# Routing stage of a two-layer decoder step: four squared distances on GpSimd in every odd group

## Chip, core, metric

One core of one Trainium2 chip runs the whole program. The metric is the device time of one execution in microseconds, as the median of several executions; lower is better.

## What is computed

The reference is one inference step of a two-layer decoder for 256 prompt tokens and 8 sample tokens (264 in all). Each layer has a token mixer (RG-LRU in the first, mLSTM in the second) and then a retrieval of experts, the same in both layers. Cut to the part that matters here:

```
s1, i1 = top_k(first keys, 16); s2, i2 = top_k(second keys, 16)     # per token and head
cand = s1[:, None] + s2[None, :]
top, pos = top_k(cand, 16)                                          # 16 picks per head, 8 heads
idx  = i1 * 128 + i2 at pos                                         # one of 16384 experts
g    = softmax(top)
act  = gelu(x . u[idx])
out  = sum over the 128 picks of a token: g * act * v[idx]
```

The kernel doesn't gather rows of `u` and `v`. It computes `gelu(x . u)` for all 16384 experts, multiplies by a matrix of routing weights that is zero where an expert wasn't picked, and multiplies by all of `v`. The routing weights of one token are a 128 x 128 matrix: row i, column j holds the sum of `g` over the picks with first index i and second index j.

## The kernel before, in words

Each layer's retrieval is `peer(l)`, written once per engine. The queries and key scores come first, then the 128 rows of `u` (a long stretch of matmuls in which VectorE also finds the top 16), then the **routing stage**, then 128 rows of `v`. GpSimd helps in the first 72 rows of `u` by making low parts of the weights (`low_rows`, lines 1233 and 1237), and is then idle until the routing stage.

The routing stage goes over the 264 tokens in 66 groups of four, once per layer. The 128 picks of a token lie on the 128 partitions. For a token, the matrix is a product of two one-hot matrices of 128 picks by 128 keys: `oh_j` (1 where the key is the second index) and `oh_i` (the weight where the key is the first index). Each group of four tokens has one of four buffers of each kind (`s`, the group's number modulo 4). The order of the work is written out by hand for each engine, with semaphores between engines:

- GpSimd, `differences`/`build` (line 1252): key number minus first index for three of the four tokens, one subtraction of 128 x 384 (both inputs broadcast). It may begin when TensorE is done with the group four before (`route_done`).
- ScalarE, `apart` and `weighted` (the helper `func`, line 887): one absolute value over the 384 columns, then for each of the three tokens a Relu of weight minus weight times distance: the weight where the distance is 0, and 0 elsewhere. The absolute value of the next group is issued ahead of the weighted one-hots of this one.
- VectorE, `build` (lines 1606 and 1610): `oh_j` of all four tokens by one compare of 128 x 512 (both inputs in SBUF), and `oh_i` of the fourth token by one fused compare and multiply of 128 x 128. `weigh` (line 1616) multiplies the result in PSUM into `G`, which holds the gelu values; here called the product. In the running loop a group's product is followed by the compare and the one-hot of the group two later.
- TensorE, `route` (the helper `mm`, line 454): waits for all three semaphores of a group and makes four matmuls of 128 x 128 in fp32 into the PSUM bank `s`; each shows as two instructions in the profile.

No DMA is issued in the stage. The weights of the first rows of `v` lie in the ring already.

Of the kernel before, what the change touches and what calls it, by code (L numbers as in the profile page):

```python
# [15 lines left out]
ALU = mybir.AluOpType  # L16
# [6 lines left out]
P = 128  # L23
TILE = 1024
SLOTS = 8
# [56 lines left out]
def decoder_step(nc, stream, cols_d, consts_d, c_d, x_d, lru_h_d, lru_conv_d, ml_conv_d, ml_n_d, gates_d, C_d,  # L82
# [11 lines left out]
    KEYS = P  # L94
# [9 lines left out]
    with ExitStack() as ctx:  # L104
# [3 lines left out]
        def sem(name):  # L108
            return ctx.enter_context(nc.semaphore(name))
# [15 lines left out]
        ident, iota, ones = (consts[:, i * P:(i + 1) * P] for i in range(3))  # L125
# [139 lines left out]
        pickT = scr(1152, 3, TOK)  # L265
        minus_w = scr(0, TOK)
        OH = 4
        BY_ACT = 3
        oh_j = [scr(2048 + i * 1024, 4, KEYS) for i in range(OH)]
        oh_i = [scr(2048 + i * 1024 + 512, 4, KEYS) for i in range(OH)]  # L270

# [96 lines left out]
        pickT_done = [sem(f"pickT_done{l}") for l in range(2)]  # L368
        pickT_ready = [sem(f"pickT_ready{l}") for l in range(2)]
        oh_i_ready = [sem(f"oh_i_ready{l}") for l in range(2)]  # L370
        oh_i_apart = [sem(f"oh_i_apart{l}") for l in range(2)]
        oh_i_abs = [sem(f"oh_i_abs{l}") for l in range(2)]
        oh_i_act_ready = [sem(f"oh_i_act_ready{l}") for l in range(2)]
# [31 lines left out]
            17, 18, 19, 21, 22, 23, 24, 26, 28  # L405

        POOL_ROWS = MIXED[0]
        lo_by_pool = [sem(f"lo_by_pool{l}") for l in range(2)]
        lam_abs = sem("lam_abs")
        ml_conv_stored = sem("ml_conv_stored")  # L410
        npr_ready = sem("npr_ready")
# [2 lines left out]
        GROUPS = TOK // 4  # L414
# [24 lines left out]
        def _(pe):  # L439
# [107 lines left out]
            for k in range(2 * NC):  # L547
# [7 lines left out]
                for i in range(2):  # L555
                    t = 3 * k + 1 + i
# [6 lines left out]
            for g in range(2):  # L563
                for c in range(NC):
                    n = g * NC + c
                    if n >= 6:
                        pe.wait_ge(lgate_act, n - 5)
                    if n == 0:
                        begins(mm(ps[:, 0, NPR:TOK], w_at(n0, 0, 0), xr[:, 0, NPR:TOK]), n0, 0)
                        last = mm(ps[:, 0, 0:NPR], w_at(n0, 0, 0), xr[:, 0, 0:NPR])  # L570
                    else:
                        last = mm(ps[:, n % 6, 0:TOK], w_at(n0, g, c), xr[:, c, :])
# [4 lines left out]
            def peer(l):  # L577
# [12 lines left out]
                n = 0  # L590
                for b, (t0, nb) in enumerate(BLOCKS):
                    for q in range(4):
                        if n >= 4:
                            pe.wait_ge(sc_ready[l], n - 3)
                        for i in range(4):
                            k = 4 * q + i
                            last = mm(ps[0:nb, 4 + n % 4, i * P:(i + 1) * P], pq[:, k, t0:t0 + nb],
                                      w_at(n0, k // 8, k % 8))
# [6 lines left out]
                def u_rows(r, first_row, by_pool=False):  # L605

                    for k in range(SLOTS):
                        row = first_row + k
                        n, j = u_tile_at(l, row)
                        mix = mixed(l, row)  # L610
                        if l == 0 and row == MIXED[1] + 1:
                            ada_part(1, 2 * 11, 5 * NC * NSEQ).then_inc(ada_done, 1)
                        rounds = r * 2 if mix else r
                        if not (isinstance(r, int) and row + SLOTS * r < 4):
                            pe.wait_ge(g_ready[l], r * SLOTS + (row - 3))
                        split_chunk(ps[:, row % 4, 0:TOK], n, j, rounds,
                                    first_half=(lo_by_pool[l], r * (SLOTS // 2) + (k // 2 + 1))
                                    if by_pool and k % 2 == 0 else None)
                        if mix:
                            if k == 0 and not (isinstance(r, int) and r == 0):  # L620
                                ada_part(1, r * 2 + 10, (r - 1) * (NC * NSEQ))
                            ada_tile(n + 1, k, j + 2, rounds)
# [14 lines left out]
                for b, (t0, nb) in enumerate(BLOCKS):  # L637
                    pe.wait_ge(picks_ready[l], b + 1)
                    for i in range(3):
                        last = nc.tensor.transpose(ps[:, 4 + b, i * P:i * P + nb], picks[0:nb, b, i, :],  # L640
                                                   ident[0:nb, 0:nb])
                    last.then_inc(pickT_done[l], 1)

                def route(r, s):


                    pe.wait_ge(oh_i_ready[l], r * OH + (s + 1))
                    pe.wait_ge(oh_i_act_ready[l], r * OH + (s + 1))
                    pe.wait_ge(oh_j_ready[l], r * OH + (s + 1))
                    if not (isinstance(r, int) and r == 0):  # L650
                        pe.wait_ge(routed[l], r * OH + (s + 1 - OH))
                    for i in range(4):
                        last = mm(ps[:, s, i:BANK:4], oh_j[s][:, i, :], oh_i[s][:, i, :])
                    last.then_inc(route_done[l], 1)
# [34 lines left out]
            n = nt = 0  # L689
# [6 lines left out]
            for j in range(3):  # L696
                need(n0, 2 * j)
                for c in range(KM):
# [5 lines left out]
                    if j == 2 or c == 0:  # L704
# [3 lines left out]
                        last = mm(ps[:, 4 + n % 4, 0:NPR], w, tokens(j, c, 0, NPR))  # L708
                    else:
                        last = mm(ps[:, 4 + n % 4, 0:TOK], w, xc[:, c, :])  # L710
# [42 lines left out]
            for hd in range(HEADS):  # L753
# [3 lines left out]
                last = mm(ps[:, 6 + hd // 2, half], pick, mrow[0:HEADS, 0:NPR])  # L757
# [124 lines left out]
        def _(act):  # L882
            def flat(v):
                return v.rearrange("p c t -> p (c t)")
# [90 lines left out]
            def peer(l):  # L975
# [63 lines left out]
                    if until == FREE_ROW:  # L1039
                        act.wait_ge(work_free[l], 1)  # L1040

                def apart(g, s):

                    act.wait_ge(oh_i_apart[l], g + 1)
                    d = flat(oh_i[s][:, 0:BY_ACT, :])
                    func(d, d, ACT.Abs).then_inc(oh_i_abs[l], 1)

                def weighted(g, s):

                    act.wait_ge(oh_i_abs[l], g + 1)  # L1050
                    for i in range(BY_ACT):
                        t = bass.ds(g * 4 + i, 1)
                        last = func(oh_i[s][:, i, :], oh_i[s][:, i, :], ACT.Relu, scale=minus_w[:, t],
                                    bias=pickT[:, 2, t])
                    last.then_inc(oh_i_act_ready[l], 1)
                act.wait_ge(pickT_ready[l], NB + 1)
                apart(0, 0)
                with act.Fori(0, GROUPS // OH) as r:
                    for s in range(OH):
                        apart(r * OH + (s + 1), (s + 1) % OH)  # L1060
                        weighted(r * OH + s, s)
                apart(GROUPS - 1, (GROUPS - 1) % OH)
                weighted(GROUPS - 2, (GROUPS - 2) % OH)
                weighted(GROUPS - 1, (GROUPS - 1) % OH)


                act.wait_ge(route_done[l], GROUPS)
# [143 lines left out]
        def _(pool):  # L1211
# [12 lines left out]
            def low_rows(l):  # L1224

                j0 = HALF[f"u{l}"]
                pool.wait_ge(lo_ready[1], j0 // 2)
                with pool.Fori(0, POOL_ROWS // SLOTS) as r:
                    for k in range(SLOTS):
                        j = j0 + 2 * k + 1  # L1230
                        if k % 2 == 0:
                            pool.wait_ge(hi_ready, r * (2 * SLOTS) + j)
                            nc.gpsimd.tensor_tensor(w_lo[:, (j - 1) % HALVES, :], half_of(FIRST[f"u{l}"] + k, 0),  # L1233
                                                    w_hi[:, (j - 1) % HALVES, :].bitcast(F32), ALU.subtract)\
                                .then_inc(lo_by_pool[l], 1)
                        pool.wait_ge(hi_ready, r * (2 * SLOTS) + (j + 1))
                        nc.gpsimd.tensor_tensor(w_lo[:, j % HALVES, :], half_of(FIRST[f"u{l}"] + k, 1),  # L1237
                                                w_hi[:, j % HALVES, :].bitcast(F32), ALU.subtract)\
                            .then_inc(lo_ready[1], 1)


            def differences(l):

                iota3 = iota.unsqueeze(1).to_broadcast([P, BY_ACT, KEYS])

                def build(r, s):

                    if not (isinstance(r, int) and r == 0):
                        pool.wait_ge(route_done[l], r * OH + (s + 1 - OH))
                    i3 = pickT[:, 0, bass.ds(r * (4 * OH) + 4 * s, BY_ACT)].unsqueeze(2)\  # L1250
                        .to_broadcast([P, BY_ACT, KEYS])
                    nc.gpsimd.tensor_tensor(oh_i[s][:, 0:BY_ACT, :], iota3, i3, ALU.subtract)\  # L1252
                        .then_inc(oh_i_apart[l], 1)
                pool.wait_ge(pickT_ready[l], NB)
                for s in range(OH):
                    build(0, s)
                with pool.Fori(1, GROUPS // OH) as r:
                    for s in range(OH):
                        build(r, s)
                for s in range(GROUPS % OH):  # L1260
                    build(GROUPS // OH, s)
# [52 lines left out]
        def _(dve):  # L1314
# [11 lines left out]
            def flat(v):  # L1326
                return v.rearrange("p c t -> p (c t)")
# [167 lines left out]
            def peer(l):  # L1495
# [107 lines left out]
                def build(g, s):  # L1603

                    j4 = pickT[:, 1, bass.ds(g * 4, 4)].unsqueeze(2).to_broadcast([P, 4, KEYS])
                    tt(oh_j[s], iota.unsqueeze(1).to_broadcast([P, 4, KEYS]), j4, ALU.is_equal)\  # L1606
                        .then_inc(oh_j_ready[l], 1)
                    for i in range(BY_ACT, 4):
                        t = bass.ds(g * 4 + i, 1)
                        last = ts(oh_i[s][:, i, :], iota, pickT[:, 0, t], pickT[:, 2, t], ALU.is_equal, ALU.mult)  # L1610
                    last.then_inc(oh_i_ready[l], 1)

                def weigh(g, s):

# [386 lines left out]
```

## Time and profile before

| what | value |
|---|---|
| median of 3 executions | 2674.71 us |
| range of the three | 2669.74 to 2675.97 us |
| the profiled execution, its own time | 2674.8 us |
| its span (first to last instruction) | 2673.0 us |
| mean granted TensorE clock | 0.964 of full speed |
| first routing stage, from GpSimd's first subtraction to the end of the last product | 741.21 to 850.12 us |
| second routing stage, likewise | 2167.88 to 2276.89 us |

Times in the profile are microseconds from the start of the span; a mean duration of one instruction is in nanoseconds. An engine's instructions overlap a little: the next starts some 0.1 us before the one before has ended, so the time that an instruction costs its engine is the distance from start to start. Granted clock 1.00 is 2.4 GHz for TensorE, 0.50 is 1.2 GHz.

### The profile page before, as it was taken

The page shows a single profiled execution, that of the slowest core. Times are in us where ns is not written, and L with a number is a line of the kernel's source. Part 1 is how long each engine was busy: PE and PEld are TensorE (multiplying, and loading weights), DVE is VectorE, ACT ScalarE, POOL GpSimd, SP SyncE. Part 2 cuts the span into 40 slices and gives each one's busy share as a digit, 9 for nine tenths or more (in the row PEclk, how much of TensorE's full clock was granted, in tenths as well). Part 3 has the DMA queues.
Part 4 walks back from the last instruction along what each step waited for, and adds up shares of the span by engine and source line. Part 5 has one row for each costly group of instructions (what it writes and reads, how often), then busy time and mean ns, then how long its engine had stood idle before and what let it go on. Part 6 is the DMA issues. An engine that isn't in the chain of part 4 may idle for free. (4 is left out here: it accounts for less than half of the span.)

```text
span 2673.0 us, 50731 instructions
## 1 busy us (share of the span) xinstructions
PE 2423.8 (91%) x17628; PEld 2198.3 (82%) x17628; DVE 1799.7 (67%) x3790; ACT 1587.6 (59%) x3060; POOL 511.4 (19%) x508
## 2 busy tenths in 40 slices
PE   6978999999977999998989977899999977999997
PEld 3658999888966999997766534899999976999997
DVE  6855588866698555556447787548885479655555
ACT  5644555576588555555526764455656579555554
POOL 0000566400053000000002331036750035000000
PEclk8989999999999999999998988999999999999999
DMA  6644444577601545453326985444445520445452
GB/s 233 258 129 147 158 157 162 176 260 257 232 14 35 185 175 186 175 186 133 98 80 254 417 312 202 142 153 168 162 163 183 175 76 0 158 175 186 174 187 95
DMA packets 74322, 455.83 MB, mean 171 GB/s; under 512 B 9680, under 2 KB 9888, under 8 KB 27632
## 3 DMA queue, kind: packets, MB, share of 16 engines
q1 hardware_dynamic: 52128, 379.61, 39.7%
q0 software_dynamic: 20336, 73.30, 7.5%
q10 hardware_dynamic: 1760, 1.68, 0.2%
q8 instruction: 55, 0.90, 0.1%
q14 instruction: 43, 0.35, 0.0%
HBM read 415.28 MB, written 39.27 MB: 170 GB/s over the span
## 5 line engine op out<-in xcount | busy, mean ns | idle before, releaser
L887 ACT ACTIVATE w_parts<-ring 128x512 fp32r<-128x512 f32 x1408 | 873.1, 632 | 817.5 <-PE ps L454 784.5
L1334 DVE TENSOR_TENSOR w_parts<-ring,w_parts 128x512 fp32r<-128x512 f32 x1192 | 821.3, 701 | 655.5 <-ACT w_parts L887 647.1
L454 PE MATMUL ps<-h_hi,w_parts 128*128 128x264 f32 x5440 | 1046.3, 290 | 74.0 <-DVE w_parts L1334 42.6
L454 PEld LDWEIGHTS ps<-h_hi,w_parts 128*128 128x128 f32 x5440 | 873.4, 192 | 102.9 <-issue 61.0
L454 PE MATMUL ps<-h_lo,w_parts 128*128 128x264 f32 x2752 | 791.5, 288 | 0.0
L454 PE MATMUL ps<-g_parts,w_parts 128*128 128x264 f32 x6144 | 748.5, 284 | 6.7 <-DVE g_parts L1639 6.7
L454 PEld LDWEIGHTS ps<-g_parts,w_parts 128*128 128x128 f32 x6144 | 748.1, 189 | 7.0 <-issue 7.0
L454 PEld LDWEIGHTS ps<-h_lo,w_parts 128*128 128x128 f32 x2752 | 530.4, 193 | 2.0
L1237 POOL TENSOR_TENSOR w_parts<-ring,w_parts 128x512 fp32r<-128x512 f32 x144 | 209.9, 1460 | 111.5 <-ACT w_parts L887 109.7
L887 ACT ACTIVATE SCR<-SCR 128x128 f32<-128x128 f32 (+3 forms) x540 | 212.8, 483 | 13.8 <-POOL SCR L1252 9.5
L454 PE MATMUL ps<-SCR 128*128 128x128 f32 x1056 | 156.0, 293 | 63.7 <-DVE SCR L1610 45.8
L1252 POOL TENSOR_TENSOR SCR<-consts,SCR 128x384 f32<-128x384 f32 x132 | 113.3, 860 | 500.7 <-DVE SCR L1599 407.6
L454 PEld LDWEIGHTS ps<-SCR 128*128 128x128 f32 x1056 | 132.3, 197 | 87.3 <-issue 70.5
L887 ACT ACTIVATE BIG<-ps 128x264 f32<-128x264 f32 (+5 forms) x454 | 172.2, 387 | 51.1 <-PE ps L454 49.4
L1233 POOL TENSOR_TENSOR w_parts<-ring,w_parts 128x512 fp32r<-128x512 f32 x72 | 103.5, 1437 | 250.3 <-ACT w_parts L887 250.2
L454 PE MATMUL ps<-w_parts,c_parts 128*18 128x512 f32 x384 | 108.8, 410 | 10.8 <-DVE w_parts L1334 9.7
L454 PE MATMUL ps<-SCR,BIG 128*32 128x512 f32 (+1 forms) x192 | 82.0, 568 | 35.6 <-DVE SCR L1769 29.7
L1639 DVE TENSOR_TENSOR g_parts<-BIG,g_parts 128x264 fp32r<-128x264 f32 x256 | 109.1, 426 | 0.0
L1760 DVE SCALAR_TENSOR_TENSOR BIG<-ps,BIG 128x512 f32<-128x512 f32 x128 | 88.0, 744 | 25.0 <-ACT BIG L887 24.4
L887 ACT ACTIVATE g_parts<-BIG 128x264 fp32r (+1 forms) x256 | 104.8, 409 | 0.0
L1606 DVE TENSOR_TENSOR SCR<-consts,SCR 128x512 f32<-128x512 f32 x132 | 102.1, 774 | 0.1
L887 ACT ACTIVATE BIG<-BIG 128x1024 f32<-128x1024 f32 (+4 forms) x90 | 85.7, 978 | 25.4 <-DMA BIG<-in_C 16.6
(194 smaller groups left out, 1724.1 us busy)
## 6 DMA issues: line engine op xcount, KB each, us to landing
ring<-in_stream SPq DMA_DIRECT2D x362, 1024.0 KB, 4.8
BIG<-in_C POOLq DMA_DIRECT2D x64, 512.0 KB, 8.8
out_C_s<-BIG POOLq DMA_DIRECT2D x64, 512.0 KB, 8.3
out_C_p<-SCR POOLq DMA_DIRECT2D x16, 256.0 KB, 8.1
x<-in_x ACTq DMA_DIRECT2D x1, 1056.0 KB, 15.1
out_y<-BIG POOLq DMA_DIRECT2D x1, 1056.0 KB, 4.2
consts<-in_consts ACTq DMA_DIRECT2D x1, 256.0 KB, 10.5
BIG<-in_gates POOLq DMA_DIRECT2D x1, 192.0 KB, 2.6
```

Source lines behind the costliest of these rows:

```text
L454: return nc.tensor.matmul(out, lhsT, rhs, start=start, stop=stop, skip_group_check=shared)
L887: return nc.scalar.activation(to, of, f, **kw_)
L1233: nc.gpsimd.tensor_tensor(w_lo[:, (j - 1) % HALVES, :], half_of(FIRST[f"u{l}"] + k, 0), w_hi[:, (j - 1) % HALVES, :].bitcast(F32), ALU.sub ...
L1237: nc.gpsimd.tensor_tensor(w_lo[:, j % HALVES, :], half_of(FIRST[f"u{l}"] + k, 1), w_hi[:, j % HALVES, :].bitcast(F32), ALU.subtract)\
L1252: nc.gpsimd.tensor_tensor(oh_i[s][:, 0:BY_ACT, :], iota3, i3, ALU.subtract)\
L1334: tt(w_lo[:, j % HALVES, :], half_of(n, half), w_hi[:, j % HALVES, :].bitcast(F32), ALU.subtract).then_inc(lo_ready[half], rows_of)
L1606: tt(oh_j[s], iota.unsqueeze(1).to_broadcast([P, 4, KEYS]), j4, ALU.is_equal)\
L1639: tt(g_lo[:, k % 2, :], BIG[:, bass.ds(r * (SLOTS * TOK) + k * TOK, TOK)], g_hi[:, k % 2, :].bitcast(F32), ALU.subtract).then_inc(g_lo_rea ...
L1760: last = stt(C_i, ps[:, m % 2, :], kw[:, hd * HC + 2 * q + i, b:b + 1], C_i, ALU.mult, ALU.add)
```

## The change

In even groups (s = 0, 2) everything stays as it was. In odd groups (s = 1, 3) GpSimd makes the difference for all four tokens (128 x 512 instead of 128 x 384), waits for its own result, and multiplies it by itself in place; ScalarE leaves out the absolute value and makes four weighted one-hots from the squares instead of three from absolute values (the indices are whole numbers, so a square is 0 or at least 1 like the absolute value); VectorE leaves out the fused compare and multiply. ScalarE's order is written anew: the absolute value of an even group is issued ahead of the weighted one-hots of the odd group before it. The semaphore that TensorE waits on for VectorE's `oh_i` counts even groups only. To have a semaphore free for GpSimd's wait on itself, two counters of the low halves (`lo_by_pool`) become one that counts on through both layers.

```diff
-        BY_ACT = 3
+        BY_ACT = (3, 4)
...
@@ TensorE
-                                    first_half=(lo_by_pool[l], r * (SLOTS // 2) + (k // 2 + 1))
+                                    first_half=(lo_by_pool, r * (SLOTS // 2) + (l * POOL_ROWS // 2 + k // 2 + 1))
...
-                    pe.wait_ge(oh_i_ready[l], r * OH + (s + 1))
+                    if s % 2 == 0:
+                        pe.wait_ge(oh_i_ready[l], r * (OH // 2) + (s // 2 + 1))
...
@@ ScalarE
-                def apart(g, s):
-
-                    act.wait_ge(oh_i_apart[l], g + 1)
-                    d = flat(oh_i[s][:, 0:BY_ACT, :])
+                def distance(r, s):
+
+                    act.wait_ge(oh_i_apart[l], r * OH + (s + 1))
+                    d = flat(oh_i[s][:, 0:BY_ACT[0], :])
                     func(d, d, ACT.Abs).then_inc(oh_i_abs[l], 1)
 
-                def weighted(g, s):
-
-                    act.wait_ge(oh_i_abs[l], g + 1)
-                    for i in range(BY_ACT):
-                        t = bass.ds(g * 4 + i, 1)
+                def weighted(r, s):
+
+                    if s % 2 == 0:
+                        act.wait_ge(oh_i_abs[l], r * (OH // 2) + (s // 2 + 1))
+                    else:
+                        act.wait_ge(oh_i_apart[l], r * OH + (s + 1))
+                    for i in range(BY_ACT[s % 2]):
+                        t = bass.ds(r * (4 * OH) + (4 * s + i), 1)
                         last = func(oh_i[s][:, i, :], oh_i[s][:, i, :], ACT.Relu, scale=minus_w[:, t],
                                     bias=pickT[:, 2, t])
                     last.then_inc(oh_i_act_ready[l], 1)
...
-                    for s in range(OH):
-                        apart(r * OH + (s + 1), (s + 1) % OH)
-                        weighted(r * OH + s, s)
...
+                    weighted(r, 0)
+                    distance(r, 2)
+                    weighted(r, 1)
+                    weighted(r, 2)
+                    distance(r + 1, 0)
+                    weighted(r, 3)
...
@@ GpSimd
-                    i3 = pickT[:, 0, bass.ds(r * (4 * OH) + 4 * s, BY_ACT)].unsqueeze(2)\
-                        .to_broadcast([P, BY_ACT, KEYS])
-                    nc.gpsimd.tensor_tensor(oh_i[s][:, 0:BY_ACT, :], iota3, i3, ALU.subtract)\
-                        .then_inc(oh_i_apart[l], 1)
+                    n = BY_ACT[s % 2]
+                    d = oh_i[s][:, 0:n, :]
+                    i_n = pickT[:, 0, bass.ds(r * (4 * OH) + 4 * s, n)].unsqueeze(2).to_broadcast([P, n, KEYS])
+                    apart = nc.gpsimd.tensor_tensor(d, iota.unsqueeze(1).to_broadcast([P, n, KEYS]), i_n, ALU.subtract)
+                    if s % 2 == 1:
+                        apart.then_inc(oh_i_raw, 1)
+                        pool.wait_ge(oh_i_raw, r * (OH // 2) + (l * GROUPS // 2 + s // 2 + 1))
+                        apart = nc.gpsimd.tensor_tensor(d, d, d, ALU.mult)
+                    apart.then_inc(oh_i_apart[l], 1)
...
@@ VectorE
-                    for i in range(BY_ACT, 4):
-                        t = bass.ds(g * 4 + i, 1)
-                        last = ts(oh_i[s][:, i, :], iota, pickT[:, 0, t], pickT[:, 2, t], ALU.is_equal, ALU.mult)
-                    last.then_inc(oh_i_ready[l], 1)
+                    if s % 2 == 0:
+                        t = bass.ds(g * 4 + 3, 1)
+                        ts(oh_i[s][:, 3, :], iota, pickT[:, 0, t], pickT[:, 2, t], ALU.is_equal, ALU.mult)\
+                            .then_inc(oh_i_ready[l], 1)
```

## Rows read from the trace of the kernel before

**Rows 1.** Page, busy time, share of the span, instructions of each engine.

```profile
PE 2423.8 (91%) x17628; PEld 2198.3 (82%) x17628; DVE 1799.7 (67%) x3790; ACT 1587.6 (59%) x3060; POOL 511.4 (19%) x508
```

**Rows 2.** Busy time in a stretch: PE, PEld, DVE, ACT, POOL, clock, DMA share, GB/s.

```profile
792.00:812.00 20.00, 14.90 (x104) 12.58 (x104) 20.00 (x39) 20.00 (x52) 11.00 (x13) 1.00 0.00 0
```

**Rows 3.** Waits from 752 to 848: who for whom, us in total, times, longest.

```profile
POOL SCR L1252 <- PE ps L454: 43.4, 59, 1.6
...
PE ps L454 <- DVE SCR L1610: 22.5, 53, 1.5
PE ps L454 <- ACT SCR L887: 3.2, 8, 0.5
...
ACT SCR L887 <- POOL SCR L1252: 0.8, 2, 0.4
```

**Rows 4.** Products (L1616): busy time, clock by stage, and the first stage's last one.

```profile
747.43:850.12 102.69, 45.18 (x66) 0.98 0.00 0
2174.20:2276.90 102.70, 45.20 (x66) 0.98 0.00 0
...
849.43 0.69 DVE L1616 TENSOR_TENSOR BIG<-ps,BIG 128x512 f32<-128x512 f32 x1 [0.65 <-PE ps L454]
```

**Rows 5.** Timeline amid the first stage: start, us, engine, line, what.

```profile
801.25 0.51 ACT L887 ACTIVATE SCR<-SCR 128x384 f32<-128x384 f32 x1
801.66 0.86 ACT L887 ACTIVATE SCR<-SCR 128x128 f32<-128x128 f32 x2
802.44 0.48 ACT L887 ACTIVATE SCR<-SCR 128x128 f32<-128x128 f32 x1
802.82 0.51 ACT L887 ACTIVATE SCR<-SCR 128x384 f32<-128x384 f32 x1
...
801.43 0.69 DVE L1616 TENSOR_TENSOR BIG<-ps,BIG 128x512 f32 x1
802.03 0.80 DVE L1606 TENSOR_TENSOR SCR<-consts,SCR 128x512 f32<-128x512 f32 x1
...
801.46 0.83 POOL L1252 TENSOR_TENSOR SCR<-consts,SCR 128x384 f32<-128x384 f32 x1 [0.78 <-PE ps L454]
```

**Rows 6.** Timeline of VectorE at the stage's end, GpSimd finished.

```profile
845.78 0.68 DVE L1606 TENSOR_TENSOR SCR<-consts,SCR 128x512 f32<-128x512 f32 x1
846.38 0.34 DVE L1610 TENSOR_SCALAR SCR<-consts,SCR 128x128 f32<-128x128 f32 x1
846.64 0.68 DVE L1616 TENSOR_TENSOR BIG<-ps,BIG 128x512 f32 x1
```

**Rows 7.** Timeline of the first stage's start.

```profile
741.21 0.83 POOL L1252 TENSOR_TENSOR SCR<-consts,SCR 128x384 f32<-128x384 f32 x1 [233.05 <-DVE SCR L1599]
741.24 1.34 DVE L1606 TENSOR_TENSOR SCR<-consts,SCR 128x512 f32<-128x512 f32 x1
742.00 1.27 POOL L1252 TENSOR_TENSOR SCR<-consts,SCR 128x384 f32<-128x384 f32 x1
742.13 0.52 ACT L887 ACTIVATE SCR<-SCR 128x384 f32<-128x384 f32 x1 [3.11 <-POOL SCR L1252]
742.51 0.84 DVE L1610 TENSOR_SCALAR SCR<-consts,SCR 128x128 f32<-128x128 f32 x1
743.23 0.82 POOL L1252 TENSOR_TENSOR SCR<-consts,SCR 128x384 f32<-128x384 f32 x1
743.27 1.33 DVE L1606 TENSOR_TENSOR SCR<-consts,SCR 128x512 f32<-128x512 f32 x1
```

**Rows 8.** GpSimd by line: count, ns shortest/median/longest, first and last start.

```profile
L1252 POOL TENSOR_TENSOR SCR<-consts,SCR x132: 821/827/1275, 741.2 to 2270.3; 128x384 f32<-128x384 f32 x132
...
L1237 POOL TENSOR_TENSOR w_parts<-ring,w_parts x144: 1270/1292/3359, 287.6 to 1991.6; 128x512 fp32r<-128x512 f32 x144
```

**Rows 9.** TensorE at the first stage's start: timeline, and stretches as in rows 2.

```profile
745.24 3.75 PE L454 MATMUL ps<-SCR 128*128 128x128 f32 x16 [5.71 <-ACT SCR L887]
...
746.00:748.00 2.00, 2.00 (x12) 2.00 (x11) 0.56 (x1) 2.00 (x6) 0.51 (x1) 0.50 0.00 0
752.00:754.00 2.00, 0.46 (x5) 0.44 (x5) 2.00 (x4) 1.85 (x5) 1.26 (x2) 1.00 0.00 0
```

More of the change, by code:

```diff
@@ L370, in decoder_step @@
         oh_i_ready = [sem(f"oh_i_ready{l}") for l in range(2)]
+        oh_i_raw = sem("oh_i_raw")
         oh_i_apart = [sem(f"oh_i_apart{l}") for l in range(2)]
@@ L407, in decoder_step @@
         POOL_ROWS = MIXED[0]
-        lo_by_pool = [sem(f"lo_by_pool{l}") for l in range(2)]
+        lo_by_pool = sem("lo_by_pool")
         lam_abs = sem("lam_abs")
@@ L1056, in peer @@
                 act.wait_ge(pickT_ready[l], NB + 1)
-                apart(0, 0)
+                distance(0, 0)
+                assert OH == 4 and GROUPS % OH == 2
                 with act.Fori(0, GROUPS // OH) as r:
-                    for s in range(OH):
-                        apart(r * OH + (s + 1), (s + 1) % OH)
-                        weighted(r * OH + s, s)
-                apart(GROUPS - 1, (GROUPS - 1) % OH)
-                weighted(GROUPS - 2, (GROUPS - 2) % OH)
-                weighted(GROUPS - 1, (GROUPS - 1) % OH)
+                    weighted(r, 0)
[4 more added lines that the diff above has]
+                    weighted(r, 3)
+                weighted(GROUPS // OH, 0)
+                weighted(GROUPS // OH, 1)
                 act.wait_ge(route_done[l], GROUPS)
@@ L1234, in low_rows @@
                                                     w_hi[:, (j - 1) % HALVES, :].bitcast(F32), ALU.subtract)\
-                                .then_inc(lo_by_pool[l], 1)
+                                .then_inc(lo_by_pool, 1)
                         pool.wait_ge(hi_ready, r * (2 * SLOTS) + (j + 1))
@@ L1242, in differences @@
             def differences(l):
-                iota3 = iota.unsqueeze(1).to_broadcast([P, BY_ACT, KEYS])
                 def build(r, s):
```

## The prediction

> **What bounds the kernel now.** I read the whole first, then the stage that the change touches, then single instructions of it. Over the whole span TensorE leads with 91% and GpSimd is last with 19% [rows 1]. That order doesn't hold in the two routing stages: in a stretch of 20 us amid the first, VectorE and ScalarE are busy without a gap, TensorE for three quarters, GpSimd for half, and no DMA moves [rows 2]. Only the stage counts. The waits inside it say the same: TensorE waits for VectorE's one-hot and a little for ScalarE, GpSimd waits 43.4 us for TensorE to hand buffers back, ScalarE waits 0.8 us in all [rows 3]. A reader should see two engines at their limit together, and one that looks half free.
>
> The pace: the first of 66 products into G starts at 747.43, the last at 849.43 [rows 4], so 102.0 us for 65 steps, 1.569 us a group, 3.14 us for a pair (even and odd). The second stage takes the same: from the start of the first product to the end of the last, 102.69 and 102.70 us [rows 4]. ScalarE makes this pace: from one absolute value at 801.25 to the next at 802.82 [rows 5], 1.57 us, of which 0.41 to the first weighted one-hot and 0.387 for each of three. VectorE alone would do a group in 1.46: 0.60 for the product (801.43 to 802.03 [rows 5]), then, when GpSimd has finished, 0.60 for the compare and 0.26 for the one-hot (845.78, 846.38, 846.64 [rows 6]). The missing 0.1 is seen in the compare, 0.68 there but 0.80 in mid-stage, where GpSimd's 0.83 runs into it [rows 5, 6].
>
> **What this collision costs, from the start of the stage.** There GpSimd issues four subtractions in a row, against two compares and two one-hots of VectorE, and nobody waits for anyone's data [rows 7]. GpSimd starts at 741.21. VectorE's compare is issued at 741.24 and ends at 742.58; as it needs 0.68, it got in at 741.90: GpSimd kept it out for 0.69 of its 0.83. The second subtraction, issued at 742.00, takes 1.27 instead of 0.82, so it got in at 742.45: the compare kept it out for 0.55. The one-hot, issued at 742.51, takes 0.84 for 0.34, yet the third subtraction is on time at 743.23: the one-hot slips in while GpSimd changes instructions, in about 0.08. The next compare, issued at 743.27, takes 1.33 again. Products into G read PSUM and keep their 0.69 beside GpSimd [rows 5]. So compare and subtraction exclude each other: two subtractions and a compare cost 0.69 + 0.55 + 0.70 + 0.08 = 2.02, as from 741.21 to 743.23.
>
> The Trainium skill ("SBUF — State Buffer", two separate sides) says that the loser on this shared port pair is blocked for the other's whole instruction. These rows show it let in 0.13 us before the other's recorded end.
>
> **The change, part by part, for one pair.**
> - ScalarE: before two absolute values and six one-hots, after one and seven: 0.41 + 7 x 0.387 = 3.12 against 3.14 [rows 5]. It gains 0.02, or 1.5 us in 66 pairs (33 a stage, two stages). This is the floor, whatever else goes well.
> - VectorE: one one-hot less, 0.26 us [rows 6], 17 us in 66 pairs. Worth nothing while ScalarE stands at 3.12.
> - GpSimd, subtractions: the even one stays, 0.82 [rows 8]; the odd one grows from 384 to 512 columns. Scaled by columns it is 1.09, holding the port for 0.96.
> - GpSimd, the square: new, 512 columns, both inputs real tensors. Nearest rows: this engine's subtraction with broadcast inputs, scaled, 1.09, and its 512-column subtraction of two full tensors into the split format, 1.29 [rows 8]; held 0.96 to 1.16. I take 0.96, because output format and engine load are those of the first row. By the Trainium skill ("GPSIMD Engine Reference", elementwise cycle accounting), some 2.6 cycles an element at 1.2 GHz make 1.11 us, an estimate that would add about 1 us to the sum.
> - GpSimd's new wait for its own subtraction: the 0.13 tail plus a signal. The only signal from GpSimd in the rows took 0.09 (742.04 to ScalarE's start at 742.13 [rows 7]). Against the 0.08 of a plain change of instruction that is 0.14, or nothing where a compare has the port meanwhile. One change in three is bare, so 0.05 a pair, bounds 0 and 0.14. Behind this wait stands the next even subtraction; for that ScalarE's absolute value waits, which stands ahead of the odd group's one-hots on ScalarE.
> - TensorE waits for one semaphore less in odd groups; the shared counters for the low halves change a number, not an instruction. Nothing, and no row moves. No DMA and no queue is touched.
>
> Sum on the port for a pair: 0.69 + 0.96 + 0.96 for GpSimd, 2 x 0.55 for the compares, 0.08 where the one-hot slips in, 0.05 for the own wait: **3.84 us**. Can VectorE keep that step? Count from the first compare's entry: GpSimd gets in at 0.55, the one-hot at 1.51, the product follows at 1.63 (0.12 after: in [rows 7] GpSimd let go at 742.45 + 0.70 = 743.15, and the instruction behind the one-hot was issued at 743.27), the second compare is issued at 2.23 and has its turn at 2.29 (behind an even subtraction) or 2.55 (behind a longer one); 0.60 + 0.60 later, at 3.49 or 3.75, the next compare is issued, whose turn comes at 3.79. It can, though with 0.04 to 0.06 to spare in places. So 0.70 more than 3.14, times 66 pairs: 46 us. The cover that GpSimd had (it worked under products and waits for TensorE) is gone, since it has no idle time left; what is late next is ScalarE, waiting for squares, then TensorE, then VectorE's products. Neither the last groups, which VectorE makes after GpSimd has finished, nor the second row of squares at the start (about 1 us a stage each, opposite signs) is counted.
>
> The profiled execution took 2674.8 against a median of 2674.71, so the base is 2674.8: **2721 us**. Bounds of the same case: the square holding the port for 1.16, +13; own wait at 0.14, +6; none, -3; columns scaled with a fixed tail (0.69 x 512/384 = 0.92 held), -5 for subtraction and square together. So 2713 to 2740.
>
> **Rivals.**
> - **The cover holds** (not slower). GpSimd alone needs 0.79 (start to start, 741.21 to 742.00) + 2 x 1.05 + 0.14 = 3.03 a pair, under ScalarE's 3.12. If compares don't keep it out in the running stage, ScalarE sets the pace and the kernel ends at 2673. For it: over the stages its median is 827 ns against a shortest of 821, hardly lengthened [rows 8]. Against it: there it starts with the product, released by the same event, and is mostly through before the compare; with no idle time it must meet the compares, as at the start. It decides only if fewer than one compare in six (0.09 of 0.55) gets in the way. 6%. Faster by more than the 0.3% that a measurement of this kernel can tell from no change would need 3.02 a pair, below ScalarE's 3.12: 2%, for what I overlook.
> - **VectorE misses its turn**: a compare comes a moment late, GpSimd takes the port again, and the pair waits 0.70 more. Once in two pairs this is 4.19 us a pair, +69, 2744. For it: the tight schedule above. Against it: GpSimd runs at most four groups ahead, then waits for buffers and leaves the port free. 14%.
> - **TensorE's clock falls**: its work is 1.15 us a group (14.90 us for 104 matmuls, 8 a group [rows 2]), so its share drops from three quarters to 60%. At half clock 16 matmuls took 3.75 us [rows 9], a pair's worth, so it would about pace the stage, with more delay in the loop of four buffers: an estimate of 4.0 to 4.2, 2732 to 2745. For it: at the start, after some 5.7 us without matmuls, the granted clock was 0.50 from 746 to 748. Against it: from 752 to 754 TensorE was busy only 0.46 of 2 us and stayed at 1.00 [rows 9]. 8%.
> - **The whole instruction excludes**: with the recorded durations in place of the 0.69 and 0.55, 0.82 + 1.09 + 1.09 + 2 x 0.68 + 0.34 = 4.70, +103, 2778. Against it: at the start it would give 0.82 + 0.68 + 0.82 + 0.34 = 2.66 us where 2.02 stand. 4%. This is the rule of the Trainium skill's page named above ("SBUF — State Buffer", two separate sides).
>
> **How the numbers follow.** The port case at 2721 has 66%, with 2713 to 2740 as its own range. Slower by over 0.3% (8 us) are this, the missed turns, the clock and the whole instruction: 92%. Same: 6%, faster: 2%. The range reaches below for a square cheaper than any row here and compares that often find the port free (two in three, 3.5 a pair, +24), above for missed turns together with a square of 1.29 (69 + 13): 2698 to 2757.
>
> **What would show it.** In the changed profile a stage should take some 24 us longer; GpSimd near 100% busy in it, no longer waiting for TensorE; the squares at 1.1, or 1.6 where a compare precedes; compares at 1.0 to 1.6 instead of 0.68 to 0.80; ScalarE with idle time behind GpSimd of about 0.7 a pair; products still 0.69. I am wrong if GpSimd still idles for TensorE, if the compares keep some 0.8, if ScalarE stays without idle time, or if the squares take under 0.9 us.

## Result and the profile after

The changed kernel takes 2712.58 us (median of 4 executions, 2710.19 to 2718.71) against 2673.66 us before: a ratio of 1.0149, 95% interval 1.0136 to 1.0161 (below, the figures in brackets behind a ratio are such an interval). That is 39 us more, where the prediction had 46 over the profiled execution. The profiled execution took 2711.91 us, its span 2710.1 us.

The stages hold the whole difference. The first ran from 741.01 to 868.02 us (127.0, before 108.9), the second from 2184.72 to 2314.17 (129.5, before 109.0): 38.6 us together, against 37.1 us of span. These are the products (now L1627) at both ends of the first stage and at the end of the second, and GpSimd's first subtraction (now L1259) of both (x2 is two instructions shown in one line):

```profile
741.01 0.83 POOL L1259 TENSOR_TENSOR SCR<-consts,SCR 128x384 f32<-128x384 f32 x1 [233.05 <-DVE SCR L1610]
...
746.36 0.69 DVE L1627 TENSOR_TENSOR BIG<-ps,BIG 128x512 f32 x1 [2.40 <-PE ps L455]
...
867.33 0.69 DVE L1627 TENSOR_TENSOR BIG<-ps,BIG 128x512 f32<-128x512 f32 x1 [0.70 <-PE ps L455]
...
2184.72 2.27 POOL L1259 TENSOR_TENSOR SCR<-consts,SCR 128x384 f32<-128x384 f32 x2 [174.53 <-DVE SCR L1610]
...
2313.48 0.69 DVE L1627 TENSOR_TENSOR BIG<-ps,BIG 128x512 f32<-128x512 f32 x1 [0.70 <-PE ps L455]
```

From the first product to the last are 121.0 us for 65 steps, 3.72 us a pair instead of 3.14 [rows 4]. Now the busy time in the same 20 us as [rows 2] (columns as there), then the waits from 752 to 848 us that answer to [rows 3]:

```profile
792.00:812.00 20.00, 12.51 (x89) 10.45 (x87) 18.98 (x28) 17.63 (x46) 19.53 (x18) 1.00 0.00 0
```

```profile
PE ps L455 <- DVE SCR L1621: 19.9, 26, 1.0
PE ps L455 <- ACT SCR L889: 15.3, 25, 0.7
ACT SCR L889 <- POOL SCR L1259: 13.8, 26, 1.6
...
POOL SCR L1259 <- PE ps L455: 0.2, 1, 0.2
```

GpSimd, half idle before, is the fullest engine (19.53 of 20 us), and its 43.4 us of waiting for buffers are 0.2. ScalarE, which waited 0.8 us, now waits 13.8 us for GpSimd. Their places are exchanged.

As in the prediction, the port is here the way to SBUF on which an instruction of GpSimd and one of VectorE exclude each other; an instruction gets in when it is let onto it. One pair of the running stage, instruction by instruction (start, us, engine, line):

```profile
802.11 1.03 POOL L1259 TENSOR_TENSOR SCR<-consts,SCR 128x512 f32<-128x512 f32 x1
803.22 1.37 POOL L1263 TENSOR_TENSOR SCR<-SCR 128x512 f32<-128x512 f32 x1
804.55 1.27 POOL L1259 TENSOR_TENSOR SCR<-consts,SCR 128x384 f32<-128x384 f32 x1
805.79 1.03 POOL L1259 TENSOR_TENSOR SCR<-consts,SCR 128x512 f32<-128x512 f32 x1
...
802.15 0.68 DVE L1627 TENSOR_TENSOR BIG<-ps,BIG 128x512 f32 x1
802.75 0.94 DVE L1617 TENSOR_TENSOR SCR<-consts,SCR 128x512 f32<-128x512 f32 x1
803.85 0.69 DVE L1627 TENSOR_TENSOR BIG<-ps,BIG 128x512 f32 x1 [0.16 <-PE ps L455]
804.46 0.68 DVE L1617 TENSOR_TENSOR SCR<-consts,SCR 128x512 f32<-128x512 f32 x1
805.06 0.85 DVE L1621 TENSOR_SCALAR SCR<-consts,SCR 128x128 f32<-128x128 f32 x1
805.83 0.68 DVE L1627 TENSOR_TENSOR BIG<-ps,BIG 128x512 f32 x1
...
802.18 0.52 ACT L889 ACTIVATE SCR<-SCR 128x384 f32<-128x384 f32 x1 [0.48 <-POOL SCR L1259]
805.86 0.52 ACT L889 ACTIVATE SCR<-SCR 128x384 f32<-128x384 f32 x1 [0.46 <-POOL SCR L1259]
```

From 802.11 to 805.79 is one pair, 3.68 us, and GpSimd's starts divide it: subtraction of 512 columns 1.11, square 1.33, subtraction of 384 columns 1.24. The shortest square in the profile takes 1038 ns and this one 1.37 us, which fits the compare of 802.75: it takes 0.94 instead of 0.68, so it was held back to 803.01, and with 0.55 on the port it kept the square out until 803.56. The subtraction of 804.55 takes 1.27 instead of 0.82 behind the compare of 804.46, which itself runs undisturbed. The one-hot at 805.06 waits (0.85 for 0.34) and delays nothing on GpSimd: the next subtraction takes its 1.03. The products keep 0.68 to 0.69.

This pair is no exception. By shape, from 752 to 848 us (busy us, mean ns of one, idle before):

```profile
L1617 DVE TENSOR_TENSOR SCR<-consts,SCR 128x512 f32<-128x512 f32 x52 | 42.6, 819 | 0.0
L1263 POOL TENSOR_TENSOR SCR<-SCR 128x512 f32<-128x512 f32 x27 | 36.9, 1368 | 2.1
...
L1259 POOL TENSOR_TENSOR SCR<-consts,SCR 128x384 f32<-128x384 f32 x26 | 33.4, 1286 | 0.0
L1259 POOL TENSOR_TENSOR SCR<-consts,SCR 128x512 f32<-128x512 f32 x26 | 26.9, 1035 | 0.2 <-PE ps L455 0.2
```

Beside their shortest times (1.038 and 0.821 us) the square loses 0.33 us a pair and the subtraction of 384 columns 0.46. Both engines read the table of key numbers, but the table is not what they exclude each other from: the square reads only its own differences and is held too.

The shapes of GpSimd's two lines over both stages (count, ns shortest/median/longest, first and last start), to set beside [rows 8]:

```profile
L1259 POOL TENSOR_TENSOR SCR<-consts,SCR x132: 821/1039/1487, 741.0 to 2307.4; 128x384 f32<-128x384 f32 x66, 128x512 f32<-128x512 f32 x66
...
L1263 POOL TENSOR_TENSOR SCR<-SCR x66: 1038/1367/1502, 743.4 to 2308.5; 128x512 f32<-128x512 f32 x66
```

### The profile page after: what moved, and what is told of

It reads as the page before. It is cut to its first block and busy times, and to the rows that moved or that the text cites. A ratio compares the mean times of both kernels' runs of the same rounds, so it can differ in the third digit from the quotient of the medians.

```text
span 2710.1 us, 50851 instructions
## 1 busy us (share of the span) xinstructions
PE 2432.0 (90%) x17628; PEld 2204.6 (81%) x17628; DVE 1823.4 (67%) x3724; ACT 1593.0 (59%) x3060; POOL 634.6 (23%) x574
## 5 line engine op out<-in xcount | busy, mean ns | idle before, releaser
L455 PE MATMUL ps<-SCR 128*128 128x128 f32 x1056 | 161.5, 300 | 96.8 <-DVE SCR L1621 48.1
L1259 POOL TENSOR_TENSOR SCR<-consts,SCR 128x384 f32<-128x384 f32 (+1 forms) x132 | 149.2, 1147 | 413.8 <-DVE SCR L1610 407.6
L1617 DVE TENSOR_TENSOR SCR<-consts,SCR 128x512 f32<-128x512 f32 x132 | 110.6, 838 | 0.1
L1627 DVE TENSOR_TENSOR BIG<-ps,BIG 128x512 f32 x132 | 90.5, 685 | 21.3 <-PE ps L455 21.0
```

Source lines behind the costliest of these rows:

```text
L455: return nc.tensor.matmul(out, lhsT, rhs, start=start, stop=stop, skip_group_check=shared)
L1259: apart = nc.gpsimd.tensor_tensor(d, iota.unsqueeze(1).to_broadcast([P, n, KEYS]), i_n, ALU.subtract)
L1627: tt(Gt, ps[:, s, :].rearrange("p (r t) -> p r t", t=4), Gt, ALU.mult).then_inc(routed[l], 1)
```

## Experiments

Theory A: compare and GpSimd exclude each other because each reads SBUF by a way that the two engines share (the port), and GpSimd's three instructions with two compares in between are the chain that sets the stage. Theory B: GpSimd's own work, ScalarE's new order or the loop of buffers would do it without any exclusion.

**Taking the exclusion away without taking work away.** The products, with one input in PSUM, kept their 0.68 to 0.69 us beside GpSimd. So the key numbers 0 to 127, which compare and one-hot read, are copied once per stage into a PSUM bank that is free then.

```diff
+                link(vec.tensor_copy(ps[:, 7, 0:KEYS], iota))
                 dve.wait_ge(pickT_ready[l], NB + 1)
...
-                    tt(oh_j[s], iota.unsqueeze(1).to_broadcast([P, 4, KEYS]), j4, ALU.is_equal)\
+                    tt(oh_j[s], ps[:, 7, 0:KEYS].unsqueeze(1).to_broadcast([P, 4, KEYS]), j4, ALU.is_equal)\
...
-                        ts(oh_i[s][:, 3, :], iota, pickT[:, 0, t], pickT[:, 2, t], ALU.is_equal, ALU.mult)\
+                        ts(oh_i[s][:, 3, :], ps[:, 7, 0:KEYS], pickT[:, 0, t], pickT[:, 2, t], ALU.is_equal, ALU.mult)\
...
```

> The changed kernel, with the key numbers copied once per stage into a free PSUM bank, from where VectorE's compare and one-hot read them; GpSimd still reads its copy in SBUF. No work is removed. Theory A (compare and GpSimd exclude each other because both inputs of the compare come from SBUF): GpSimd alone needs 0.79 + 1.11 + 1.1 = 3.0 us a pair, so ScalarE's 3.12 or the loop of four buffers (about 3.24) sets the pace: 2672 to 2682 us, GpSimd's even subtraction and square at 0.82 and 1.03 to 1.04. Theory B (the stage is slow because GpSimd's own three instructions and the order of ScalarE's work are slow, whatever the port does): no change from the changed kernel, 2709 to 2715.

Measured: 2679.32 us, 1.0018 of before (1.0008 to 1.0028). All but some 5 of the 39 us are gone, with every instruction still there. The lines of this kernel (over both stages, columns as above):

```profile
L1259 POOL TENSOR_TENSOR SCR<-consts,SCR x132: 824/932/1041, 742.3 to 2277.9; 128x384 f32<-128x384 f32 x66, 128x512 f32<-128x512 f32 x66
L1618 DVE TENSOR_TENSOR SCR<-ps,SCR x132: 679/681/692, 742.5 to 2281.8; 128x512 f32<-128x512 f32 x132
...
L1622 DVE TENSOR_SCALAR SCR<-ps,SCR x66: 402/402/404, 743.1 to 2280.9; 128x128 f32<-128x128 f32 x66
L1263 POOL TENSOR_TENSOR SCR<-SCR x66: 1038/1039/1041, 744.2 to 2279.0; 128x512 f32<-128x512 f32 x66
```

No square is longer than 1041 ns, no compare longer than 692: the exclusion is gone on both sides. First to last product takes 106.0 us, 3.26 a pair. That is near the 3.24 at which the expectation put the loop of four buffers, and above ScalarE's 3.12; which of the two holds it there was not isolated. Theory B falls.

The same split in two, the one-hot alone from PSUM, and the compare alone:

> The changed kernel; only VectorE's one-hot of the even groups reads the key numbers from PSUM, the compare stays with both inputs in SBUF. Theory A (the one-hot slips in while GpSimd changes instructions and costs GpSimd nothing): the one-hot falls from 0.85 to 0.3 us, but the two compares hold GpSimd as before: 2709 to 2714. Rival (VectorE's turns, with the one-hot's wait among them, pace the stage): 0.5 us a pair comes back, 33 us, 2680 to 2690.

> The changed kernel; only VectorE's compare reads the key numbers from PSUM, the one-hot stays in SBUF. Theory A (the compares alone cost the time, 2 x 0.45 to 0.55 us a pair on GpSimd): nearly the whole loss comes back, 2673 to 2684. Rival (the one-hot has its part, or GpSimd itself is the bound): 2690 or more.

Measured: the one-hot alone 2706.62 us (1.0118 of before, 1.0101 to 1.0135), the compare alone 2686.7 us (1.0053, 1.0037 to 1.007). So the compare alone gives back 26 of the 39 us and the one-hot alone 6: the compare carries most of the loss. Both expectations missed, the first by 2 us (2709 was its lower end), the second by 3 (2684 was its upper). With the compare still in SBUF a pair takes 3.69 us in both stages, and the square stands at 1367 ns, as in the changed kernel:

```profile
L1263 POOL TENSOR_TENSOR SCR<-SCR x66: 1039/1367/1371, 744.2 to 2305.4; 128x512 f32<-128x512 f32 x66
```

What the one-hot gives back hardly comes from the running pace, which is 3.68 here against 3.69 in the changed kernel, and 3.25 both with the compare alone and with both in PSUM. What the profiles show of it lies in the first 8 to 16 groups of a stage, where TensorE's granted clock is still low (0.50 from 744 to 752 us in the changed kernel).

**The kernel before, with the same move of the key numbers.**

> The kernel before, with the key numbers for compare and one-hot in PSUM in the same way. Theory A (ScalarE sets the pace before the change, 3.12 to 3.14 us a pair): the compare falls to 0.68, VectorE gets idle time, and the time stays within 3 us of before, 2670 to 2677. Rival (VectorE sets the pace before the change): the 0.1 us a group that collisions cost comes back, 132 x 0.1 = 13 us, 2660 to 2663.

Measured: 2673.63 us, 0.9994 (0.9985 to 1.0004). In the same 20 us VectorE now has a little idle time, and ScalarE has none:

```profile
792.00:812.00 20.00, 14.82 (x104) 12.58 (x104) 19.87 (x39) 20.00 (x52) 10.66 (x13) 1.00 0.00 0
```

So ScalarE set the pace before the change, and the collisions that were there cost nothing that shows. Relieving VectorE could not have paid.

**Doubling the suspected chain.** A second square in odd groups; a distance of 0 stays 0 and one of 1 or more stays 1 or more, so the weighted one-hots don't change.

```diff
-                        apart.then_inc(oh_i_raw, 1)
-                        pool.wait_ge(oh_i_raw, r * (OH // 2) + (l * GROUPS // 2 + s // 2 + 1))
-                        apart = nc.gpsimd.tensor_tensor(d, d, d, ALU.mult)
+                        for k in range(2):
+                            apart.then_inc(oh_i_raw, 1)
+                            pool.wait_ge(oh_i_raw, r * OH + (l * GROUPS + s + k))
+                            apart = nc.gpsimd.tensor_tensor(d, d, d, ALU.mult)
```

> The changed kernel with the odd group's square taken twice in a row (fourth power; the weighted one-hots stay the same). Theory A (GpSimd's instructions, with the compares in between, are the chain that sets the stage, without slack): each pair gets 1.03 plus 0.08 us longer, 66 x 1.11 = 73 us over the changed kernel, 2780 to 2792. Rival (VectorE's missed turns or ScalarE's waits set the pace and GpSimd has slack): well under 60 us more.

Measured: 2780.46 us, 1.0404 (1.0388 to 1.042), 68 us over the changed kernel: 1.03 us for each of 66 pairs, a little under the 1.11 put. First to last product takes 155.8 and 155.5 us. GpSimd is as full as before the doubling, and TensorE's granted clock is low (columns as in [rows 2]):

```profile
800.00:808.00 8.00, 5.53 (x28) 4.87 (x29) 6.86 (x10) 4.90 (x13) 7.76 (x8) 0.76 0.00 0
808.00:816.00 8.00, 6.64 (x28) 5.77 (x28) 6.31 (x9) 6.12 (x16) 7.69 (x7) 0.50 0.00 0
```

What is added on GpSimd arrives in the time nearly in full: there is no slack beside it.

**The change without its square.** ScalarE takes the absolute value of 512 columns in odd groups; the order on ScalarE is again one absolute value ahead.

```diff
-                    d = flat(oh_i[s][:, 0:BY_ACT[0], :])
+                    d = flat(oh_i[s][:, 0:BY_ACT[s % 2], :])
...
-                        apart.then_inc(oh_i_raw, 1)
-                        pool.wait_ge(oh_i_raw, r * (OH // 2) + (l * GROUPS // 2 + s // 2 + 1))
-                        apart = nc.gpsimd.tensor_tensor(d, d, d, ALU.mult)
```

> The changed kernel without the square: GpSimd makes the difference for all four tokens of an odd group, ScalarE takes the absolute value of 512 columns there, then the four weighted one-hots; VectorE leaves out its one-hot in odd groups as in the change. Theory A (without the square GpSimd has idle time again and ScalarE is the bound): ScalarE needs 0.41 + 0.52 + 7 x 0.387 = 3.64 us a pair, 0.5 over before: 2703 to 2712, ScalarE without idle time, GpSimd waiting for TensorE again. Rival (the wider subtraction and the compares are what hurts): ScalarE with idle time behind GpSimd.

Measured: 2714.57 us, 1.0152 (1.0133 to 1.0171), 3 us above what was expected. GpSimd waits for TensorE again (40.3 us between 760 and 840). The second stage is as expected, 3.62 us a pair (117.6 us from first to last product) with ScalarE busy all the time and the clock at 1.00. The first stage takes 3.93 (127.9 us), and there the clock comes and goes; a stretch of the second stage, then two of the first:

```profile
2220.00:2300.00 80.00, 50.93 (x354) 42.58 (x352) 72.57 (x111) 80.00 (x200) 41.12 (x44) 1.00 0.00 0
```

```profile
816.00:824.00 8.00, 7.02 (x35) 6.28 (x35) 6.80 (x11) 7.24 (x19) 3.98 (x5) 0.59 0.00 0
824.00:832.00 8.00, 4.51 (x36) 4.01 (x36) 7.13 (x11) 7.80 (x20) 3.90 (x5) 1.00 0.00 0
```

That the clock is what lengthens the first stage was not tried separately. Where the clock held, in the second stage, a pair takes 3.62 us, little less than the changed kernel's 3.69 running pace: without the square ScalarE's work sets the stage, with it GpSimd's. The square does relieve ScalarE, and costs on GpSimd about what it saves.

**Three tokens instead of four in odd groups,** VectorE making the fourth one-hot everywhere.

```diff
-        BY_ACT = (3, 4)
+        BY_ACT = (3, 3)
...
-                    if s % 2 == 0:
-                        t = bass.ds(g * 4 + 3, 1)
-                        ts(oh_i[s][:, 3, :], iota, pickT[:, 0, t], pickT[:, 2, t], ALU.is_equal, ALU.mult)\
-                            .then_inc(oh_i_ready[l], 1)
+                    t = bass.ds(g * 4 + 3, 1)
+                    ts(oh_i[s][:, 3, :], iota, pickT[:, 0, t], pickT[:, 2, t], ALU.is_equal, ALU.mult)\
+                        .then_inc(oh_i_ready[l], 1)
```

> The changed kernel with three tokens instead of four in odd groups: GpSimd subtracts and squares 384 columns, ScalarE makes three weighted one-hots, VectorE makes the fourth in every group as before the change. Theory A (the shared port): GpSimd's holds are 3 x 0.69, the compares 2 x 0.55, changes 0.1 to 0.2, so 3.3 us a pair, and VectorE with four turns for three GpSimd instructions somewhat more: 3.3 to 3.6, 2685 to 2705. Rival (no exclusion, only engine time counts): VectorE 2.92, ScalarE 0.41 + 6 x 0.387 = 2.73, GpSimd 2.6, so faster than before, 2660.

Measured: 2700.6 us, 1.0105 (1.0089 to 1.012), 3.58 us a pair in both stages. Here VectorE is the full engine and GpSimd has idle time:

```profile
792.00:812.00 20.00, 12.80 (x91) 10.74 (x91) 20.00 (x34) 15.83 (x40) 15.95 (x18) 1.00 0.00 0
```

VectorE's own work would be 2.92 us a pair; the rest is waiting inside its instructions (one-hot 595 ns on average between 760 and 840, compare 746). The rival, by which only engine time counts, is off by 40 us.

**A version meant to beat both,** with the port free and the work dealt out anew.

```diff
-        BY_ACT = (3, 4)
+        BY_ACT = (3, 4, 3, 3)
...
-                    distance(r, 2)
-                    weighted(r, 1)
+                    weighted(r, 1, (r, 2))
                     weighted(r, 2)
-                    distance(r + 1, 0)
-                    weighted(r, 3)
+                    weighted(r, 3, (r + 1, 0))
...
```

> A version meant to beat both: compare and one-hots read the key numbers from PSUM; of four groups, group 1 has GpSimd square four tokens, group 3 three tokens, groups 0, 2 and 3 leave the fourth token to VectorE; ScalarE takes the even groups' absolute values between the weighted one-hots of the odd group before. Theory A (with the port free, engine times count): per four groups ScalarE 2 x 0.41 + 13 x 0.387 = 5.85, VectorE 4 x 1.21 + 3 x 0.38 = 5.98, GpSimd 5.5 us, so 3.0 us a pair at best, 2664 to 2671. Rival (the loop of four buffers or missed turns remain): 2674 or more.

Measured: 2678.64 us, 1.0014 (1.0005 to 1.0023). The expectation failed; a pair takes 3.24 us, not 3.0. No engine is full:

```profile
792.00:812.00 20.00, 13.88 (x98) 11.90 (x99) 18.33 (x35) 18.75 (x48) 16.70 (x19) 1.00 0.00 0
```

Between 760 and 840 TensorE waits 20.8 us for VectorE, VectorE 5.8 us for TensorE and GpSimd 10.5 us for TensorE, which points to hand-overs between engines; adding up engine times comes out too low. Which of the loops closes last was not isolated. No version tried here is faster than the kernel before.

## Why the prediction was right

**The place and the mechanism** were right. The time is lost in the two stages, ScalarE was the floor (unchanged with VectorE relieved), GpSimd became the bound, and the compare is what lengthens it. The runs with key numbers in PSUM show this on both engines, and the doubled square shows that GpSimd has no slack. Measured were 2712.58 us where 2721 was forecast: within the whole range, and 0.4 us below the port case's own 2713 to 2740. The size came out too high.

**The sum** was 3.84 us a pair, and the running stage shows 3.68; averaged over the stages it is 3.72 and 3.80. Two terms were too high. First, the 512 columns: the subtraction took 1.03 to 1.04, not 1.09, and kept the port from 802.11 to 803.01, 0.90 instead of 0.96; the square likewise, since the compare of 804.46 was let in at once, 0.90 after the square got in at 803.56. That is 0.12 a pair, 8 us. The low end that I put (a fixed tail, 0.92) was the better scaling. The high end, 1.29, doesn't apply: two full tensors read no slower than broadcast ones (1.038 us for the shortest square, 1.035 for the subtraction in the mean), so what makes the split of the weights slow is something else, not shown here. The estimate of 1.11 us for 512 columns that the prediction worked out from the Trainium skill ("GPSIMD Engine Reference", elementwise cycle accounting) is 0.07 above the row.

Second, the own wait: in mid-stage the compare has the port in exactly that gap, so the lower bound of 0 holds, and another 0.05, 3 us, goes. Holds, compares and a change of instruction add up: 0.69 + 0.90 + 0.90 + 2 x 0.55 + 0.10 = 3.69.

The 0.15 a pair between 3.84 and 3.69 is 10 us, yet the forecast is only 7 us off (46 against 39). The rest is luck: the slow starts of the stages, which the sum left out, cost some 3 us more after the change than before.

**The signs.** Most came as put: GpSimd full and no longer waiting for buffers, ScalarE idle behind it (0.53 us a pair, 0.7 put), products at 0.69, the stages 18 and 20 us longer (24 put). One did not: compares were to take 1.0 to 1.6 us, and "some 0.8" was to count against the prediction. In the running stage every second compare takes 0.68, the others 0.94, 0.82 in the mean. The exclusion falls on GpSimd's instructions instead, the square at 1.37 and the subtraction of 384 columns at 1.29. So the waits had their sides wrong: the compare comes when GpSimd's instruction is nearly or just done, waits little, and makes GpSimd's next one wait.

**The port.** 0.55 for the compare held to 0.01 us, at the start and in the running stage. A sum by whole recorded durations, 4.70 a pair, was not seen. The Trainium skill's rule that the loser waits for the whole instruction ("SBUF — State Buffer", two separate sides) is right in kind, and too long by 0.13 us an instruction in these rows. The one-hot gets in earlier still: the one of 805.06 ends at 805.91 and needs 0.34, so it got in at 805.57, 0.25 before the recorded end of the subtraction (805.82). Why is not shown.

**VectorE's turns.** I had 0.04 to 0.06 us to spare; there were idle times of 0.12 to 0.23 us before about half of the products, waiting for TensorE, and the order of one pair repeats in the next, so turns were not missed. In the kernel with three tokens, with four VectorE instructions at the port for three of GpSimd, VectorE does become the bound.

**TensorE's clock.** It stayed at 1.00 in the running stage, though the cold start lasted longer in the second stage (0.71 still from 2210 to 2218), the likely reason for its 2.5 us more. With the one-hot alone in PSUM the clock was back to 1.00 there, and that second stage took no longer than the first (126.0 us each). The changed kernel, then that one:

```profile
2210.00:2218.00 8.00, 5.81 (x31) 5.63 (x31) 6.53 (x9) 5.90 (x16) 6.14 (x6) 0.71 0.00 0
```

```profile
2210.00:2218.00 8.00, 4.62 (x32) 3.87 (x32) 7.65 (x12) 7.08 (x19) 7.84 (x7) 1.00 0.00 0
```

The clock was not tried by itself. That the clock can fall in this stage is seen in the kernel without the square and the one with two.

**The cover.** In the running stage every compare met GpSimd: one of a pair held up the square, the other the subtraction of 384 columns. The case in which ScalarE keeps the pace came near only with the key numbers in PSUM (3.26 a pair against 3.12). The prediction's limit of one compare in six was a slip as well: 0.09 a pair out of two holds of 0.55 is one compare in twelve.

## What to carry to other kernels

An engine that is half idle is no free engine when it shares a way to memory with one that is at its limit: add up how long each instruction excludes the other, not how long the engine is busy. Here one input in PSUM took a VectorE compare out of that contest at no cost in its own time (0.68 us either way). And before work is moved off an engine, find out whether it is that engine that sets the pace: here another one stood at the same limit, so the best case was 1.5 us.

## What was not expected

The one-hot reads its key numbers from PSUM more slowly than from SBUF (402 against 334 ns), while the compare stays at 0.68. TensorE's granted clock comes and goes in two of the kernels: over stretches of 8 us amid the first stage it lies between 0.50 and 0.76 with two squares (from 760 to 856) and between 0.57 and 1.00 without the square, while the changed kernel keeps 1.00 there with the same matmuls at 3.68 us a pair. In the kernel without the square TensorE shows 7.02 of 8 us busy at 0.59 and 4.51 at 1.00, so a busy share is read together with the clock: slower matmuls swell it. And at that low clock the stage with two squares was still paced by GpSimd (7.7 of 8 us busy): a slow TensorE alone cost it nothing that shows.
